# Hybrid SSD and gMLP layer on eight cores: PSUM banks by turns in part 1, gate columns loaded last, main stream three supertiles behind

### What does this kernel compute?

```python
def hybrid_layer(x, c, conv_prev, ssm_prev, w_ada, b_ada, ...):
    mod = jax.nn.silu(c) @ w_ada + b_ada               # 3 x 1024 columns
    shift, scale, gate = jnp.split(mod, 3, axis=-1)
    h = rms_norm(x, g_pre) * (1 + scale[:, None]) + shift[:, None]
    z, xbc, dt_raw, u, v, gt = jnp.split(h @ w_in, ...)
    xbc, conv_new = causal_conv(xbc, conv_prev, conv_w, conv_b)   # 4 taps, 1536 channels
    y, ssm_new = ssd_scan(x_heads, softplus(dt_raw + dt_bias), -exp(a_log), B, C, ssm_prev)
    ssd_out = (y + d_skip * x_heads) * silu(z)
    gmlp_out = silu(gt) * u * gmlp_spatial(layer_norm(v, g_v, beta_v), w_s, b_s)
    out = x + gate[:, None] * rms_norm(concat(ssd_out, gmlp_out) @ w_out, g_post)
```

### What was edited?

`LAG` goes from 2 to 3, so part 1 has one more step. The convolution of the own half's second supertile (g = n + 1) is divided: pairs 4 and 5 in step n + 1, pairs 0, 1, 2 in the last step of part 1 as before, pair 3 in part 2. The load of stored supertile 1 (`hl`, 1) goes from the last step to step n. In part 1 the two `psG` banks are taken in turn by all kinds of work. The gate's four `w_ada` blocks go from SyncE's queue to GpSimd's, behind `wx`, `wg`, `wv`, `wu`; the weights are now issued after the first `rv`. The transposition of shift and scale is done in two halves in `psX`.

```diff
-LAG = 2
+LAG = 3
 def GATE_AT(n):
-    return min(3, n)
+    return min(LAG + 1, n)
...
-        g = n if first else f
-        cv = conv or first
+        second = LAG > 2 and k == n + 1
+        g = n if first else n + 1 if second else f
+        cv = conv or first or second
+
+        def ct(i, value=0):
+
+            t = {1: 4, 3: 5}.get(i) if second else i
+            return t if value else cv and t is not None
...
-        add(cv, "xb", g, 0)
-        add(cv, "xa", g, 0)
+        add(ct(0), "xb", g, ct(0, 1))
+        add(ct(0), "xa", g, ct(0, 1))
...
         add(k == n - 1, "hl", 0)
+        add(LAG > 2 and first, "hl", 1)
...
-                add(cv and i < n and not (i == 1 and t < 3), w, n + i, t)
+                add(cv and i < n and not (i == 1 and t != 3), w, n + i, t)
...
-            banks = [0 if kind in ("g", "u", "z") else 1] if part == 1 else [turn]
+            banks = [turn]
...
-            if part == 2:
-                turn = 1 - b_
+            turn = 1 - b_
...
-            for blk in range(12):
+            for blk in range(8):
...
-            e.wait_ge(ada_mm, 4)
-            e.dma_start(out=wx[:, :, 0:512], in_=w_in_v[:, :, C_XBC:C_XBC + 512]).then_inc(d_wx[0], 16)
...
+            def load_weights():
+
+                e.wait_ge(ada_mm, 4)
+                e.dma_start(out=wx[:, :, 0:512], in_=w_in_v[:, :, C_XBC:C_XBC + 512]).then_inc(d_wx[0], 16)
+                e.wait_ge(ada_mm, 6)
...
+                    if step == ("rv", "F", 0):
+                        load_weights()
+                    if step == ("rv", "F", 1):
+
+                        for blk in range(8, 12):
+                            e.wait_ge(ada_mm, blk - 3)
+                            e.dma_start(out=ada[blk % 4][:], in_=w_ada[:, blk * 256:(blk + 1) * 256].rearrange(
+                                "(k p) m -> p k m", p=128)).then_inc(d_ada[4 + blk % 4], 16)
...
-            e.wait_ge(row_out, 2)
-            for sub in range(16):
-                r = e.matmul(psQ[:, sub * 5:sub * 5 + 5], lhsT=modrow[0:5, sub * 128:(sub + 1) * 128], rhs=cmF[0:5, 0, 0:5],
-                             start=True, stop=True)
+                if blk in (5, 7):
+                    half = blk // 7
+                    e.wait_ge(row_out, half + 1)
+                    for sub in range(8 * half, 8 * half + 8):
+                        r = e.matmul(psX[0][:, sub * 5:sub * 5 + 5], lhsT=modrow[0:5, sub * 128:(sub + 1) * 128],
+                                     rhs=cmF[0:5, 0, 0:5], start=True, stop=True)
```

More of the change, by code:

```diff
@@ L81, in part1 @@
         add(ml, "g", m, 0)
-        add(cv, "tp", g, 0)
+        add(ct(0), "tp", g, ct(0, 1))
         add(ml, "ge", m, 0)
@@ L90, in part1 @@
         add(f_ok(fn), "rv", "F", fn)
-        add(cv, "sl", g, 0)
+        add(ct(0), "sl", g, ct(0, 1))
         add(ml, "u", m, 0)
@@ L96, in part1 @@
         add(f_ok(fn), "xs", "F", fn)
-        add(cv, "xb", g, 1)
-        add(cv, "xa", g, 1)
+        add(ct(1), "xb", g, ct(1, 1))
+        add(ct(1), "xa", g, ct(1, 1))
         add(ml, "vn", m, 0)
@@ L104, in part1 @@
         add(ml, "ge", m, 1)
-        add(cv, "tp", g, 1)
+        add(ct(1), "tp", g, ct(1, 1))
         add(conv or ml, "dp", k)
         add(k == GATE_AT(n), "gt", 0)
-        add(cv, "xb", g, 2)
-        add(cv, "xa", g, 2)
+        add(ct(2), "xb", g, ct(2, 1))
+        add(ct(2), "xa", g, ct(2, 1))
         add(conv or ml, "cu", k)
@@ L115, in part1 @@
         add(ml, "ue", m, 1)
-        add(cv, "tp", g, 2)
-        add(cv, "sl", g, 1)
+        add(ct(2), "tp", g, ct(2, 1))
+        add(ct(1), "sl", g, ct(1, 1))
         add(f_ok(fn), "tr", "F", fn, 1)
@@ L124, in part1 @@
         add(mn, "rv", "M", m + 1)
-        add(cv, "sl", g, 2)
-        add(cv, "xb", g, 3)
-        add(cv, "xa", g, 3)
+        add(ct(2), "sl", g, ct(2, 1))
+        add(ct(3), "xb", g, ct(3, 1))
+        add(ct(3), "xa", g, ct(3, 1))
         add(full, "vs", m, 1)
@@ L131, in part1 @@
         add(ml, "ge", m, 2)
-        add(cv, "tp", g, 3)
+        add(ct(3), "tp", g, ct(3, 1))
         add(full, "vn", m, 1)
@@ L138, in part1 @@
         add(k < 2, "ws", k, 2)
-        add(cv, "xb", g, 4)
-        add(cv, "xa", g, 4)
-        add(cv, "sl", g, 3)
+        add(ct(4), "xb", g, ct(4, 1))
+        add(ct(4), "xa", g, ct(4, 1))
+        add(ct(3), "sl", g, ct(3, 1))
         add(ml, "g", m, 3)
         add(ml, "ge", m, 3)
-        add(cv, "tp", g, 4)
+        add(ct(4), "tp", g, ct(4, 1))
         add(mn, "tr", "M", m + 1, 1)
@@ L148, in part1 @@
         add(ml, "u", m, 3)
-        add(cv, "sl", g, 4)
+        add(ct(4), "sl", g, ct(4, 1))
         add(ml, "ue", m, 3)
@@ L168, in seq @@
                 add(True, *step)
-        seq(("g", m, 0), ("ge", m, 0), ("mx", m - 1, 1), ("me", m - 1, 1), ("wss",), ("hl", 1), ("hc", n + 1),
+        seq(("g", m, 0), ("ge", m, 0), ("mx", m - 1, 1), ("me", m - 1, 1), ("wss",),
             ("sq", "M", s), ("v", m, 0), ("rv", "M", s),
@@ L500, in build @@
         d_const, d_gv, d_rows, d_scr, d_gr5 = (sem(x) for x in ("d_const", "d_gv", "d_rows", "d_scr", "d_gr5"))
-        d_ada = [sem("d_ada%d" % i) for i in range(4)]
+        d_ada = [sem("d_ada%d" % i) for i in range(8)]
         d_ws, d_wx, d_wu, d_wv, d_wg, d_wz, d_wout = (
@@ L545, in pair_no, with last_xb @@
             return N["xs"][("xs", S, s)]
+        def last_xb(g):
+            return max(m for (_, g_, _t), m in N["xb"].at.items() if g_ == g)
         def chunks(S, s):
@@ L561, in ht_ready @@
         def ht_ready(e, S, s):
-            slot, c_ = g_use[("tr", S, s, 1)]
-            e.wait_ge(g_free[slot], c_)
+            for h in range(2):
+                slot, c_ = g_use[("tr", S, s, h)]
+                e.wait_ge(g_free[slot], c_)
         def part1_over(e):
@@ L719, in pool_prog @@
             e.memset(hT[0][:, :, 1:4], 0.0).then_inc(halo_in, 1)
-            e.wait_ge(ada_mm, 4)
-            e.dma_start(out=wx[:, :, 0:512], in_=w_in_v[:, :, C_XBC:C_XBC + 512]).then_inc(d_wx[0], 16)
[L723 to L728, removed]
             e.wait_ge(minus_half, 2)
             e.wait_ge(zeroed, 1)
+            def load_weights():
+                e.wait_ge(ada_mm, 4)
+                e.dma_start(out=wx[:, :, 0:512], in_=w_in_v[:, :, C_XBC:C_XBC + 512]).then_inc(d_wx[0], 16)
+                e.wait_ge(ada_mm, 6)
+                e.dma_start(out=wx[:, :, 512:1024], in_=w_in_v[:, :, C_XBC + 512:C_XBC + 1024]).then_inc(d_wx[1], 16)
+                e.dma_start(out=wx[:, :, 1024:1552], in_=w_in_v[:, :, C_XBC + 1024:C_DT + 16]).then_inc(d_wx[2], 16)
+                for w_, c_, d_ in ((wg, C_G, d_wg), (wv, C_V, d_wv), (wu, C_U, d_wu)):
+                    for hf in range(2):
+                        e.dma_start(out=w_[:, :, hf * 512:(hf + 1) * 512], in_=w_in_v[:, :, c_ + hf * 512:c_ + (hf + 1) * 512]
+                                    ).then_inc(d_, 16)
             for step in plan:
@@ L747, in pool_prog @@
                     if g >= 2:
-                        last = ("xb", g - 2, 5 if g - 2 >= n else 4)
-                        e.wait_ge(x_full, 2 * N["xb"][last])
+                        e.wait_ge(x_full, 2 * last_xb(g - 2))
                     src = hT[(g - 1) % 2][:, :, 257:260]
@@ L915, in pe_prog @@
                     m = N["xb"][step]
-                    if t == 0:
+                    if t == 0 or (g, t) == (n + 1, 4):
                         if g < n:
@@ L1135, in pe_prog @@
                     for blk in range(8, 12):
-                        e.wait_ge(d_ada[blk % 4], 16 * (blk // 4 + 1))
+                        e.wait_ge(d_ada[4 + blk % 4], 16)
                         for kc in range(8):
@@ L1412, in dve_prog @@
                         e.wait_ge(ada_mm, 9)
-                        e.tensor_tensor(out=modfm[:], in0=psQ[:, 0:80].rearrange("p (b v) -> p b v", v=5),
+                        e.tensor_tensor(out=modfm[:], in0=psX[0][:, 0:80].rearrange("p (b v) -> p b v", v=5),
                                         in1=badaf[:, :, None].to_broadcast([128, 16, 5]), op=ALU.add).then_inc(mod_ready, 1)
```

### Where does the old version spend its time?

One profiled execution on the slowest core, in us unless ns is written; L12 is line 12 of the kernel. 1 busy time (PEld: TensorE's weight loads), 2 busy tenths in 40 slices (PEclk: granted clock), 3 DMA queues, 4 the chain that ended last, 5 costly groups with the idle time before them and its releaser, 6 DMA issues.

```text
span 1644.5 us, 34353 instructions; the slowest of 8 cores (1624.8 to 1644.5 us)
## 1 busy us (share of the span) xinstructions
PE 1435.5 (87%) x11958; PEld 1010.5 (61%) x11958; DVE 1018.1 (62%) x2076; ACT 858.2 (52%) x1489; POOL 626.5 (38%) x474
## 2 busy tenths in 40 slices
PE   5665999999999889898985899999999999999866
PEld 2343757766766666676754466666666666666532
DVE  0245656777777777766643477666776667666733
ACT  1235545555555555554542466666666666666541
POOL 1000212222222222222110466666666666666564
PEclk9665999999999999999997799999999999999987
DMA  8993112333333222121111422222222212222112
GB/s 238 191 213 103 56 51 78 104 104 103 103 95 88 77 78 76 68 78 65 39 58 53 129 78 78 78 78 78 78 78 78 77 66 78 78 78 72 40 60 103
DMA packets 78807, 144.82 MB, mean 88 GB/s; under 512 B 9613, under 2 KB 50583, under 8 KB 78639
## 3 DMA queue, kind: packets, MB, share of 16 engines
q1 hardware_dynamic: 59759, 108.50, 19.8%
q0 software_dynamic: 18880, 34.11, 9.8%
HBM read 121.02 MB, written 38.39 MB: 97 GB/s over the span
## 4 chain that ended last, share of the span: by engine, by line
PE 45%; DVE 26%; issue 9%; ACT 6%; POOL 5%; DMA 4%; SPq 3%; DVEq 0%; ACTq 0%; POOLq 0%
DVE acc L1462 13%; PE psX L933 11%; PE psG L897 10%; PE psO L1129 8%; PE psO L956 4%; POOL EW L836 3%; DVE tmpo L1674 2%; DVE ZS L1641 2%; SPq L602 2%; DMA ada<-w_ada 2%; PE psG L1002 1%; ACT EW L1362 1%; DMA xin<-xp 1%; DVE stats L1517 1%; DVE bufC L1507 1%
## 5 line engine op out<-in xcount | busy, mean ns | idle before, releaser
L1462 DVE SCALAR_TENSOR_TENSOR acc<-psX,smallc,acc 128x256 f32<-128x256 f32 (+1 forms) x1092 | 443.2, 472 | 82.2 <-ACT acc L1233 82.2
L933 PE MATMUL psX<-hT,wx 128*128 128x259 bf16 (+1 forms) x2912 | 368.9, 282 | 57.6 <-DVE acc L1462 51.1
L933 PEld LDWEIGHTS psX<-hT,wx 128*128 128x128 bf16 x2912 | 283.5, 100 | 135.7 <-issue 69.6
L1233 ACT ACTIVATE acc<-psX,smallc 128x256 f32<-128x256 f32 (+1 forms) x364 | 198.6, 561 | 305.7 <-PE psX L933 305.4
L836 POOL TENSOR_TENSOR EW<-EW,mCBT 128x1024 bf16<-128x1024 bf16 x66 | 139.6, 2126 | 203.3 <-ACT EW L1362 203.0
L738 POOL TENSOR_TENSOR small<-small,smallc 128x2 f32<-128x2 f32 (+1 forms) x33 | 23.0, 697 | 400.8 <-DVE small L1403 400.8
L897 PE MATMUL psG<-hT,wz 128*128 128x256 bf16 (+1 forms) x1088 | 130.1, 274 | 14.1 <-DVE bufC L1507 12.1
L897 PE MATMUL psG<-hM,wu 128*128 128x256 bf16 (+1 forms) x1088 | 131.9, 276 | 7.0 <-ACT sgt L1309 4.8
L1129 PE MATMUL psO<-wout,gC 128*128 128x512 bf16 x528 | 129.7, 390 | 4.5 <-DVE tmpo L1674 4.5
L897 PE MATMUL psG<-hM,wg 128*128 128x256 bf16 (+1 forms) x1088 | 128.0, 272 | 2.5 <-ACT bufB L1320 1.7
L1129 PE MATMUL psO<-wout,bufB 128*128 128x512 bf16 x528 | 126.0, 383 | 0.0
(11 more groups left out here) (182 smaller groups left out, 2254.5 us busy)
## 6 DMA issues: line engine op xcount, KB each, us to landing
xin<-xp SPq DMA_DIRECT2D x32, 512.0 KB, 4.7
xin<-xc SPq DMA_DIRECT2D x32, 512.0 KB, 4.4
res<-xc SPq DMA_DIRECT2D x32, 512.0 KB, 4.7
yc<-res POOLq DMA_DIRECT2D x32, 512.0 KB, 4.4
ada<-w_ada SPq DMA_DIRECT2D x12, 1024.0 KB, 14.7
ht_scr<-hM SPq DMA_DIRECT2D x16, 512.0 KB, 2.9
gc_scr<-bufC SPq DMA_DIRECT2D x16, 512.0 KB, 2.6
hT<-ht_scr SPq DMA_DIRECT2D x16, 512.0 KB, 4.0
```

Of the source, the lines that this page charges most:

```text
L933: r = e.matmul(dst, lhsT=wx[:, kc, (2 * t + c) * 128:(2 * t + c + 1) * 128], rhs=hT[g % 2][:, kc, 4:132] if g == 2 * n else hT[g % 2][:, k ...
L1233: e.activation(out=dst, in_=src, func=AF.Identity, scale=cw[:, i, 3:4], bias=cb[:, i:i + 1]).then_inc(acc_full, 1)
L1462: op = e.scalar_tensor_tensor(out=dst, in0=src, scalar=cw[:, i, k:k + 1], in1=dst, op0=ALU.mult, op1=ALU.add)
```

### What were the times without the change?

| what | value |
| --- | --- |
| median of 3 runs | 1640.84 us (1639.29 to 1641.93) |
| the profiled execution: its own time / span of its slowest core | 1646.17 us / 1644.5 us |
| spans of the cores | 1624.8 to 1644.5 us |
| TensorE (matmul) busy | 1435.5 us, 87% |
| VectorE / ScalarE / GpSimd busy | 62% / 52% / 38% |
| mean granted TensorE clock, slowest core | 0.943 |

### What was expected?

TensorE was taken as the bound, idling at the start and nearly always busy in full steps. Start and extra step +2 us, part 2 -4, halo wait -4 and banks -18 summed to about -24 us: 1617 us, range 1596 to 1638.

### Did it help?

Run time stayed within half a per cent, down by 0.35%.

The kernel after took 1635.01 us (median of 7 runs, 1633.73 to 1636.39) against 1640.84 us (median of 7 runs, 1638.31 to 1644.41). The ratio is 0.9965, 95% interval 0.9954 to 0.9977: 5.8 us faster, where 24 us had been forecast.

What follows compares the result with a forecast made beforehand.

Steps and rivals of the forecast that it cites:

- The 14.5 us wait at the start goes with the late gate columns: Second state-only step: the 14.48 us load wait is removed, so the step takes about 39 us and ends near 145 us.
- The third state-only step takes 30 us, and full steps start near 174 us: Start of part 1: an added state-only step of 30 us, full pairs from near 174 instead of 161.81 us, 12 us lost.
- A main-only step with two convolution pairs takes 33 us: Part 1: the added step takes about 33 us, judged from a step with three pairs that took 35.0 us.
- The DMA wait at 779 us goes, -4 us: End of part 1: the 4.57 us halo load wait at 779.39 us goes, its load being issued a step earlier; -4 us.
- Two pairs leave part 2, -4 us: Part 2: two convolution pairs fewer there, -4 us.
- Banks by turns, -18 us: Part 1: transposes wait less for banks (0.76 and 0.72 us a step), part returned; 1.1 us in 16 steps, -18 us.
- The way to the other side: State-only steps at 39 us each, main-only step as long as a full one, bank gain returned: near 1648 us; slower 0.08.
- the terms of the larger distance: Third state-only step, one full step of about 43 us out, a main-only step in, halo wait gone, pairs leaving part 2.

### Why the forecast of 24 us came out at 6

**The main cause.** The change is two gains and a loss. Loading the gate's columns last gives 13.7 us (alone, 1626.79 us for 1640.49 us). Banks by turns give 18.6 us more (1608.22 us with both). Letting the main stream trail by three supertiles instead of two costs 27 us (1635.01 us with all three). What is left is 6 us. With the old distance of two, and all else of the change, the kernel took 1608.22 us, 2% less than before. The parts are not independent: with fixed banks the larger distance costs 37 us (1664.04 for 1626.79 us), and at the larger distance banks by turns give 29 us.

**Where those 27 us arise.** Medians over the eight cores, from the timelines, in us; mark k is the first cumulative-sum matmul of step k, and "first full step" is step 2 or step 3:

| stretch | two behind, banks by turns, late gate columns | after (three behind) | difference |
| --- | --- | --- | --- |
| start to the mark of the first full step | 158.9 | 193.1 | +34.2 |
| full steps up to mark 15 (first one with the gate's matmuls: 54.7) | 54.7 + 12 x 42.6 | 54.7 + 11 x 42.6 | -42.6 |
| mark 15 to mark 16 | 46.7 | 45.4 | -1.3 |
| the extra step, main stream and two convolution pairs | none | 37.0 | +37.0 |
| last two stretches of part 1 | 36.2 + 19.7 | 37.0 + 19.4 | +0.5 |
| to the first and second output projections | 62.7 + 21.3 | 63.4 + 18.5 | -2.1 |

Sum: +25.7 us; the slowest core, which is what is timed, adds about 1 us. A full step does the state-only and the main work of one supertile together in 42.6 us. The change takes one such step apart: the two halves run one after the other and cost 34.2 + 37.0 us. The windows of after on its slowest core show what is lost (mark 1 to mark 2 of the state-only steps, a full step, the extra step; columns: stretch, its length, busy us and count of PE, PEld, DVE, ACT and POOL, granted clock, DMA share, GB/s):

```profile
121.50:158.20 36.70, 24.66 (x165) 17.96 (x165) 20.87 (x47) 18.55 (x31) 2.75 (x3) 0.69 0.39 131
...
549.60:592.20 42.60, 38.53 (x359) 29.66 (x359) 30.38 (x69) 24.77 (x45) 9.98 (x11) 1.00 0.20 75
765.10:802.10 37.00, 32.41 (x282) 24.91 (x283) 24.32 (x58) 19.34 (x33) 7.33 (x9) 1.00 0.21 72
```

No engine is busy for more than 24.66 us of the 36.7 us between two state-only marks, and TensorE's share is that high only because its clock is low. The length is in the main that of a chain across engines. The timeline of VectorE in the third step of after shows two of the links:

```profile
160.03 0.19 DVE L1613 TENSOR_TENSOR dtdF<-dtw,exF 128x32 f32<-128x32 f32 x1 [4.37 <-ACT exF L1301]
160.14 2.44 DVE L1488 SCALAR_TENSOR_TENSOR acc<-psX,smallc,acc 128x256 f32<-128x256 f32 x6
...
166.04 0.17 DVE L1429 TENSOR_SCALAR small<-small 128x2 f32<-128x2 f32 x1 [2.19 <-ACT xs L1209]
167.15 2.97 DVE L1419 TENSOR_SCALAR xs<-xin,small 128x1024 bf16<-128x1024 f32 x2 [0.94 <-POOL small L755]
```

VectorE works in order: the taps of a pair stand behind a small product that waits 4.37 us for the exponential, and the normalised input waits for ScalarE and then GpSimd; TensorE waits behind both, 6.08 us for the second. In a full step TensorE has main matmuls to do meanwhile. The low clock has a smaller part. With extra matmuls put into the third state-only step, its granted clock rose from 0.82 to 0.90, the step still took 35.0 us for 36.5, and the wait of 6.1 us stayed. How long it would be at full clock throughout is open.

**Point by point.**

- *The 14.5 us wait at the start goes with the late gate columns.* Right in mechanism and size. Put back alone, the early gate columns cost 12.6 us; done alone, the late ones gained 13.7 us. In before the four blocks' issues held SyncE's queue for 27 us, and the input tile stood behind them (two rows of SyncE's timeline, then one of the chain that ended last):

```profile
66.26 27.24 SPq L602 DMA_DIRECT2D ada<-w_ada  x4
93.59 12.72 SPq L596 DMA_DIRECT2D xin<-xp  x2
```

```profile
104.83 21.52 DMA xin<-xp
```

  The Trainium skill, "DMA: Bandwidth & Descriptors", section "Issuing engines are not separate DMA queues", says that DMAs run on the same 16 engines whichever engine starts them, and that starting them elsewhere saves the issuer's time only. The trace agrees: with the columns on GpSimd the DMA share from 60 to 110 us stayed at 1.12 (1.11 before). What moved the input forward was the order and the freed issuer; the runs do not separate the two. It was issued from 74.27 us on instead of 93.59 us, and its second half took 10.2 us from issue to landing instead of 21.5 us.
- *The third state-only step takes 30 us, and full steps start near 174 us.* This step of the sum failed. It took 36.5 us and full steps started at 178 us. Its length was put at that of the second step (39 us) less the mask work, which is the preparation of the spatial weights that only the first two steps do. The second step took 36.5 us as well: in it TensorE waited 4.00 us for the masked weights, in the third it waited 1.72 us for the taps and 6.08 us for the next input instead. The chain that makes these waits contains no mask work. The 174 us also hold a slip: 108 us, 39 us and 30 us make 177.
- *A main-only step with two convolution pairs takes 33 us.* This failed as well: it took 37.0 us. It was derived from a step with three pairs (35.0 us in before) by taking off one pair, as if TensorE stayed as busy. In that step TensorE hardly waited (0.84, 0.84 and 0.55 us). In the step with two pairs it is busy for 32.4 us, but waits 3.3 us for the time-step values of VectorE and 1.1 us for a transpose's evacuation by ScalarE. About 1 us of the length comes with banks by turns: with fixed banks the same step took 35.9 us. The step with three pairs behind it did not stay at 35.0 us either: it took 36.9 us or, on the slowest core and two others, 38.6 us.
- *The DMA wait at 779 us goes, -4 us.* Failed, a wrong attribution: the wait is for stored supertile 0, whose load the change does not move. It was 4.00 us in after.
- *Two pairs leave part 2, -4 us.* The interval between the first two output projections fell from 21.3 to 18.5 us: 2.8 us.
- *Banks by turns, -18 us.* The size came out at the old distance (18.6 us; 29 us at the new one), but by luck, as the reason was right only in small part. It was computed as 1.1 us less waiting in each of 16 steps. A full step at full clock got only 0.2 us shorter, 42.7 to 42.5 us, as one wait moved and a new one of 1.2 us came. At the old distance the medians over the cores put the gain at 4.6 us before the first full step, where transposes had stood behind each other in one bank at a low clock (the two causes are not separated), about 5 us in the full steps up to mark 15, and 6 us at the handover to part 2. About half of those 5 us are steps of 44 us that disappear, in which the granted clock had fallen to 0.96 on the mean; the slowest core had five of them. The rest is that cores end closer together (1613.0 to 1623.8 us with fixed banks, 1599.3 to 1604.7 us with turns), since the slowest core is what is timed. At the new distance the same three places give 10, 9 and 8 us.
- *The way to the other side: half clock, a main-only step as long as a full one, bank gain returned, 1648 us.* The first came near: the state-only steps took 35 to 40 us between marks, below full clock. The main-only step took 37.0 us, between the forecast of 33 us and the 42.6 us of a full one. The bank gain was not returned, and that kept the change on the faster side.

In sum, the terms of the larger distance were given about 9 us of loss in all (27 at the start without the stall, -43, +33, -4, -4); they measured 27. The largest misses are the start (34 us for 27), the extra step (37 for 33) and the DMA wait (0 for -4). The other two terms were forecast at 33 us of gain (14.5 and 18) and measured 32.

### What carries over to other kernels?

When two streams share a loop step, price a change of their distance as one paired step taken out and two unpaired ones put in, and take the unpaired lengths from a trace of such a step as it stands: a step with less work fell back on its chain through the other engines here, and did not get shorter by what was left out. Count fixed and alternating PSUM banks over the slowest core and the whole run, the thinly filled steps at the start and the handover included: here these gave more than the full steps, from which the forecast was made. Before a load wait is put down to a DMA that the change moves, read which issue lands at its end.

### What did the runs show of the hardware?

- In some full steps with fixed banks (1 to 5 of 12 by core) the granted clock of TensorE fell for a moment, right behind short waits of 0.48 and 0.72 us: the mean clock of such a step was 0.96, and a 16-matmul group of 128x256 took 3.47 us instead of 1.91 us in it; the step was 1.5 us longer. No such step was seen with banks by turns; that the waits bring the drop about is inferred from this. This is the change between half and full rate (1.2 and 2.4 GHz). The Trainium skill, "TensorE: Matmul & The Clock Gate", section "Part 1: The HAM clock gate", describes these two rates and that activity decides between them; the traces agree, with pairs of 128x259 groups at 3.63 us and 1.96 us, and with the granted clock of the third state-only step, which rose from 0.82 to 0.90 when extra matmuls were put into it.
- With the 16 DMA engines full (share 1.1) and transfers of 1 MB already under way in SyncE's queue, the next issue there took up to 11 us (5.22, 11.06 and 10.23 us in the chain of before) instead of the 0.45 us of the first one, and everything behind it in that queue was late by as much. The share alone does not make an issue long: with the gate's columns on GpSimd and the same share, the input's two issues on SyncE took 0.33 and 0.73 us, and the four issues on GpSimd 4.09 us together.
